# Compressed scores head by head, with query parts of the next group between them

### What does this kernel compute?

```python
sc = jnp.einsum("bhgqd,bhnd->bhgqn", qb, kc).astype(f32)
pc = masked_softmax(sc, cmp_end[None, :] <= t[:, None], -1)
o_c = jnp.einsum("bhgqn,bhnd->bhgqd", pc.astype(vc.dtype), vc)
...
ps = masked_softmax(ssel, ms[:, :, None], (-2, -1))
o_s = jnp.einsum("bhgqnk,bhqnkd->bhgqd", ps.astype(vg.dtype), vg)
...
pw = masked_softmax(sw, mw, -1)
o_w = jnp.einsum("bhgqk,bhkd->bhgqd", pw.astype(vwb.dtype), vwb)
...
o = gb[..., 0:1] * o_c + gb[..., 1:2] * o_s + gb[..., 2:3] * o_w
```

### Which lines change?

Three edits. The compressed scores are computed head by head instead of token tile by token tile; behind each of the first three heads stands a query part of the next group (k = 0, 1, 2), and the wait for the split queries is per head from head 2 on. In step 1 three query parts (k = 3, 4, 5) come ahead of the turn of the compressed unit; steps 2 and 3 have one part each instead of two, and the steps from 5 on keep theirs. The clearings of the accumulators for the second to fourth modulation vector move from ahead of the multiply-adds of steps 0, 8 and 16 to behind those of steps 1, 9 and 17.

```diff
--- before.py
+++ after.py
@@ -483,8 +483,6 @@
             if h == 0:
                 dve.wait_ge(*s.loaded[t % s.n_ring].at(16 * (t // s.n_ring + 1)))
                 if k == 0:
-                    if j + 1 < s.j1 - s.j0:
-                        ada_clear(dve, s, j + 1)
                     dve.wait_ge(*s.bias_in.at(16 * (j + 1)))
                 if t:
                     dve.wait_ge(*s.mac.at(t))
@@ -2457,16 +2455,20 @@
             if u >= 3:
                 pe.wait_ge(att_exp, u - 2)
             if is_cmp(u):
-                pe.wait_ge(q_lo, 4 * (g + 1))
+                pe.wait_ge(q_lo, 4 * g + 2)
                 nc.tensor.matmul(o[:], identb[:], causal_c[:].unsqueeze(2).to_broadcast([P, TT, GQA, 32]), start=True,
                                  stop=False, skip_group_check=True)
-                for i in range(TT):
-                    for h in range(GQA):
+                for h in range(GQA):
+                    if h >= 2:
+                        pe.wait_ge(q_lo, 4 * g + h + 1)
+                    for i in range(TT):
                         o_ = o[:, (i * GQA + h) * 32:(i * GQA + h + 1) * 32]
                         q = q2[:, g % 2, h, i * P:(i + 1) * P]
                         nc.tensor.matmul(o_, q, kc2_hi[:, g, :], start=False, stop=False, skip_group_check=True)
                         m = nc.tensor.matmul(o_, q, kc2_lo[:, g, :], start=False, stop=(i == TT - 1 and h == GQA - 1),
                                              skip_group_check=True)
+                    if g + 1 < NKV and h < GQA - 1:
+                        q_part_pe(pe, g + 1, 0, h)
             else:
                 for br, i, c0 in PIECES[kind]:
                     w = (i + 1) * P
@@ -2531,6 +2533,7 @@
                 return [2 * (s // NSG) + s % NSG // 10]
             return []
 
+        CLEAR_STEPS = (1, KD + 1, 2 * KD + 1)
         MOD_STEPS = (NSG - 1, 2 * NSG - 1, 3 * NSG - 1, 3 * NSG + 1)
         TAIL_STEP = 3 * NSG + 2
         O_STEPS = (36, 38, 40)
@@ -2585,6 +2588,8 @@
             elif kh == 1:
                 m.then_inc(wo.mm.sem, 1)
 
+        Q_PARTS = {1: (3, 4, 5), 2: (6,), 3: (7,), 5: (0, 1), 6: (2, 3), 7: (4, 5), 8: (6, 7)}
+
         def attention_pe(pe):
             pe.wait_ge(att_const, 8)
             pe.wait_ge(kv_v, 8)
@@ -2592,7 +2597,7 @@
             pe.wait_ge(vcz_made, 1 + GQA)
             for s in range(NS):
                 g, j = divmod(s, NSG)
-                q_parts = [2 * (j % 5) + k for k in range(2)] if g + 1 < NKV and j % 5 != 4 and j < 9 else []
+                q_parts = Q_PARTS.get(j, ()) if g + 1 < NKV else ()
                 for u in units_of(s):
                     scores_pe(pe, u)
                 if s >= TAIL_STEP:
@@ -2600,11 +2605,15 @@
                         turn_pe_unit(pe, u)
                 if s >= 2 and (s - 2) % NSG:
                     values_pe(pe, units_of(s - 2))
+                if j == 1:
+                    for k in q_parts:
+                        q_part_pe(pe, g + 1, 0, k)
                 if 1 <= s < TAIL_STEP:
                     for u in units_of(s - 1):
                         turn_pe_unit(pe, u)
-                for k in q_parts:
-                    q_part_pe(pe, g + 1, j // 5, k)
+                if j > 1:
+                    for k in q_parts:
+                        q_part_pe(pe, g + 1, j // 5, k)
                 if s in MOD_STEPS:
                     mod_sum_pe(pe, MOD_STEPS.index(s))
                 if s == EARLY_TILE:
@@ -2712,6 +2721,8 @@
                         recip_dve(dve, u)
                     if s < 4 * KD and j == 0:
                         mac_half_dve(dve, ada_b2, s, 1)
+                    if s in CLEAR_STEPS:
+                        ada_clear(dve, ada_b2, 1 + CLEAR_STEPS.index(s))
                 if g + 1 < NKV and j in (4, 9):
                     q_heads_dve(dve, g + 1, j // 5)
                 if s == 1:
```

### What does the profiler show before the change?

How to read it: one execution, slowest core, us unless ns; L and a number is a source line. 1 busy time by engine, 2 the same in 40 slices (tenths; PEclk the granted TensorE clock), 3 DMA queues, 4 the chain that set the end, 5 groups by cost and what they waited for, 6 DMA issues and landing times. The chain is left out here.

```text
span 1322.5 us, 19051 instructions
## 1 busy us (share of the span) xinstructions
PE 1217.0 (92%) x7036; PEld 941.2 (71%) x7036; DVE 1039.2 (79%) x1337; ACT 777.6 (59%) x1034; POOL 271.5 (21%) x324
## 2 busy tenths in 40 slices
PE   4999999599999999799988999988959999999996
PEld 3877777477777777649976777766747777777762
DVE  6788768789999998765765777753678999999976
ACT  3423224477777777734544656775247777777762
POOL 0122221200000000228103544545040000000022
PEclk7999999699999999999997999979979999999998
DMA  9878882599999999932943333250459999999973
GB/s 357 299 277 305 307 318 98 190 372 392 383 409 385 401 387 383 364 114 80 294 116 126 115 112 106 94 218 33 147 190 354 388 402 384 402 386 394 384 269 133
DMA packets 111955, 359.29 MB, mean 272 GB/s; under 512 B 8048, under 2 KB 16476, under 8 KB 111850
## 3 DMA queue, kind: packets, MB, share of 16 engines
q1 hardware_dynamic: 89992, 282.10, 58.1%
q0 software_dynamic: 17296, 60.38, 12.9%
q10 hardware_dynamic: 4594, 15.84, 2.9%
HBM read 329.94 MB, written 25.21 MB: 269 GB/s over the span
## 5 line engine op out<-in xcount | busy, mean ns | idle before, releaser
L1478 DVE TENSOR_TENSOR w_lo<-raw,w_hi 128x2048 fp32r<-128x2048 f32 x189 | 433.5, 2298 | 47.2 <-ACT w_hi L1472 45.3
L1472 ACT ACTIVATE w_hi<-raw 128x2048 fp32r<-128x2048 f32 x189 | 362.3, 1917 | 77.7 <-PE bank L247 76.8
L245 PE MATMUL bank<-w_lo,xe_hi 128*128 128x512 f32 x512 | 211.5, 413 | 1.1 <-DVE xe_lo L1435 1.1
L247 PE MATMUL bank<-w_hi,xe_hi 128*128 128x512 f32 x512 | 204.0, 398 | 0.0
L246 PE MATMUL bank<-w_hi,xe_lo 128*128 128x512 f32 x512 | 203.7, 398 | 0.0
L235 ACT ACTIVATE w_hi<-raw 128x2048 fp32r<-128x2048 f32 x37 | 70.6, 1910 | 111.3 <-PE bank L247 87.0
L1376 POOL DMA_INDIRECT xg<-scratch_u,tok x32 | 32.0, 1000 | 477.2 <-PE bank L1397 444.9
L245 PE MATMUL bank<-u_lo,w_hi 128*128 128x512 f32 x288 | 121.0, 420 | 5.2 <-DVE u_lo L409 3.2
L245 PEld LDWEIGHTS bank<-w_lo,xe_hi 128*128 128x128 f32 x512 | 97.3, 190 | 30.5 <-issue 7.0
L246 PE MATMUL bank<-u_hi,w_lo 128*128 128x512 f32 x288 | 117.0, 406 | 0.0
L247 PE MATMUL bank<-u_hi,w_hi 128*128 128x512 f32 x288 | 116.9, 406 | 0.0
(11 more groups left out here) (352 smaller groups left out, 2253.5 us busy)
## 6 DMA issues: line engine op xcount, KB each, us to landing
raw<-in_w_gu_dram SPq DMA_DIRECT2D x128, 1024.0 KB, 7.8
raw<-in_w_down_dram SPq DMA_DIRECT2D x64, 1024.0 KB, 6.8
ada<-in_ada_w_dram POOLq DMA_DIRECT2D x48, 512.0 KB, 5.6
ada<-in_ada_w_dram SPq DMA_DIRECT2D x32, 512.0 KB, 3.8
scratch_y<-ye ACTq DMA_DIRECT2D x30, 512.0 KB, 7.4
raw<-in_conv_w_in_dram SPq DMA_DIRECT2D x12, 1024.0 KB, 14.3
mod_w<-in_ada_w_dram SPq DMA_DIRECT2D x8, 1024.0 KB, 14.0
raw<-in_w_kv_dram SPq DMA_DIRECT2D x6, 1024.0 KB, 7.7
```

Source lines behind the costliest of these rows:

```text
L245: nc.tensor.matmul(o, lh, rl, start=start, stop=False)
L247: return nc.tensor.matmul(o, lh, rh, start=False, stop=stop)
L1472: nc.scalar.activation(w_hi[:, hslot, :], raw[:, slot, :], ACT.Copy).then_inc(hi_done, 1)
L1478: nc.vector.tensor_tensor(w_lo[:, slot, :], raw[:, slot, :], w_hi[:, hslot, :].bitcast(F32), ALU.subtract).then_inc(lo_done, 1)
```

### What were the times without the change?

| what | value |
|---|---|
| median of 3 runs | 1327.55 us |
| the profiled execution: its time, its span | 1324.23 us, 1322.5 us |
| busy over the span: PE, PEld, DVE, ACT, POOL | 92%, 71%, 79%, 59%, 21% |
| mean granted TensorE clock over the span | 0.96 of full |
| compressed scores start (L2461), groups 0 and 1 | 700.54 us, 755.17 us |
| compressed scores of group 1, last matmul (L2468) | starts at 758.97 us |
| clearing of an accumulator (L458) in step 0 of group 0 | 709.45 us, 0.91 us long |

### What happened to the run time?

The kernel now needs 0.65% more time.

The changed kernel takes 1334.99 us, the median of 16 runs (1328.91 to 1340.97); the kernel before, run beside it, takes 1325.72 us (16 runs, 1319.23 to 1331.17). The ratio is 1.0065, with a 95% interval of 1.0050 to 1.0081: slower by 9 us. The profiled execution has a span of 1336.2 us, where that of the kernel before has 1322.5 us, so the two traces differ by 13.7 us, somewhat more than the medians.

A forecast was written before the change was run, and what follows sets the result against it. The prediction took TensorE, busy nearly all the time in attention, to set the pace. Clock 9 plus idle 3, minus stall 3.6 and emptier steps 1.5, gave 7 us faster: 1320.5 us, range 1312 to 1327.

The forecast's parts named there:

- with a 512-column query part behind each of three heads I expect most of this to go, say 9 of 11.5 us: Compressed scores, groups 0 to 2: mixing in full-width query matmuls wins back 9 of 11.5 us lost to slow clock.
- the strongest way to the other side: Groups 1 and 2: new stall keeps clock low, delays softmax, loses 5 us more than gained; 1330 us, no own chance.
- The wait itself: Behind head 0 in groups 1 and 2: TensorE stalls for ScalarE's modulation row copy, 1.8 us twice, 3.6 us lost.
- The idle in group 0: Group 0: shorter waits for last query heads (2.2 us) and first scaled probabilities (2.0 us), plus moved clearing; 3 us gained.
- The emptier steps: Steps 2 and 3: fewer query parts leave less to cover the softmax chain; 0.5 us a group, 1.5 us lost.

### Why was the prediction wrong?

The prediction was 7 us faster, 1312 to 1327 us; the kernel came out 9 us slower, outside the range.

**The main cause.** In groups 1 and 2 the first query part, now behind head 0 of the compressed scores, waits until ScalarE has copied the modulation row out of bank 7. TensorE idles for 2.74 and 1.83 us in the middle of small matmuls, and the granted clock is 0.67 and 0.66 of full over the 21.0 and 20.0 us up to the turn of the compressed probabilities. With the row copies alone moved ahead of the exponentials in ScalarE's queue, the kernel took 1321.66 us instead of 1334.99 us, and its ratio to the kernel before went from 1.0065 to 0.9990, about 10 us. With the wait alone added to the kernel before, that became slower by 0.93% (0.61 to 1.24%), as much as the whole change or more.

**The step that failed: "with a 512-column query part behind each of three heads I expect most of this to go, say 9 of 11.5 us".** The step was to take away the time lost to a slow clock. That held for group 0, where nothing waits: the window from the scores to the turn went from 0.61 to 1.00 of full clock and from 13.1 us (behind 2.2 us of idle) to 11.0 us. Whether the mixed parts did this or the idle ahead of the scores, which also went, no run parts. In groups 1 and 2 the clock loss doubled and more: by window length times missing clock it was 3.4 us and 1.7 us before, and about 7 us each after. The prediction priced the wait and the clock apart, though the wait stands in the very stretch that the clock term was to heal. It named this as the strongest way to the other side (the stall keeps the clock low), but priced it at 1330 us and left that outside its range; the kernel came out 5 us above even that.

How wait and clock hang together shows when the same delay is filled with repeated 512-column mask matmuls. The clock stayed at 1.00, and the stretch of group 1 took 15.4 us; it takes 21.0 us with the idle and 12.8 us with neither. So about 2.6 us are the delay and 5.6 us the clock. That kernel took 1327.14 us, 1.0042 of the kernel before (1.0016 to 1.0068), an interval that overlaps that of the changed kernel, so the times alone do not settle it; its median clock over the whole execution was 0.967, against 0.961.

The page "TensorE: Matmul & The Clock Gate" of the Trainium skill says, in its section "What's actually happening", that the clock is gated by how busy TensorE has been recently, and in "HAM oscillation" it describes a kernel in which waits for DMA between short bursts of matmuls make each next burst start at half clock. The waits of that kernel were longer than those here. The traces agree in kind: 0.67 with the idle of 2.74 us, 1.00 with matmuls in its place. A busy share of 100% in the profile did not keep the clock up either: the old batch of 32-column matmuls, 12.00 of 12.00 and 10.50 of 10.50 us busy, was granted 0.72 and 0.84.

**The wait itself: 1.8 us twice foreseen, 2.74 and 1.83 us measured.** The mechanism and the place were right. Group 1 was a little worse, since TensorE came to the scores 0.9 us earlier and ScalarE did not.

**The idle in group 0: a gain of 3 us foreseen, none measured.** From the end of the query projections to the scores of group 1, before and after:

```profile
698.33:755.17 56.84, 50.90 (x433) 40.46 (x434) 41.45 (x118) 33.11 (x88) 24.37 (x29) 0.88 0.36 115
...
700.24:754.29 54.05, 46.09 (x435) 36.21 (x435) 40.86 (x116) 32.09 (x84) 25.39 (x29) 0.97 0.39 123
```

TensorE's idle time grew from 5.9 to 8.0 us; its busy time fell by 4.8 us, for the same matmuls ran at 0.97 instead of 0.88 of full clock. So the 2.8 us that group 0 gives in these two traces all come from the clock. The five other traces agree: with the old order in group 0 TensorE is busy for 50.7 to 50.9 us and idle for 5.9 to 7.2 us, with the new one busy for 46.0 to 47.6 us and idle for 6.8 to 8.0 us. Part of this is a sum counted twice: the prediction took the missing clock over the whole 24.00 us of its window, 6.7 us, though TensorE was busy for 19.47 us of them, and then counted the idle again.

The wait for the last query heads (2.2 us) went, as foreseen. The wait for the scaled probabilities did not shrink by half, it went from 2.0 to 1.9 us: the parts ahead of the turn fill time, but with the faster batch TensorE also arrives earlier. Then a wait of 4.0 us for GpSimd appeared in step 2. It was hidden before, when TensorE had two query parts there at half clock. The timelines of VectorE and GpSimd in step 1 of group 0, kernel after:

```profile
712.38 5.06 POOL L2745 TENSOR_SCALAR prob<-prob,rsum,gates 128x512 f32<-128x512 f32 x2 [1.20 <-DVE rsum L2709]
...
713.16 0.91 DVE L458 MEMSET acc<- 128x1024 f32 x1 [0.16 <-issue]
713.98 2.23 DVE L240 TENSOR_TENSOR w_lo<-raw,w_hi 128x2048 fp32r<-128x2048 f32 x1
```

And the kernel before:

```profile
714.77 4.12 POOL L2734 TENSOR_SCALAR prob<-prob,rsum,gates 128x512 f32<-128x512 f32 x2 [1.21 <-DVE rsum L2700]
...
715.30 2.27 DVE L240 TENSOR_TENSOR w_lo<-raw,w_hi 128x2048 fp32r<-128x2048 f32 x1
```

The same two scalings take 1.95 us in other steps. Beside the subtraction they take 4.12 us, and 5.06 us with the clearing put in front of it. In both traces they end 1.2 to 1.3 us behind the subtraction, and the clearing of 0.91 us puts that end back. The prediction counted the moved clearing as a gain and did not ask what it lands beside. In group 1 another of the moved clearings does give something: a wait of 1.56 us for GpSimd, behind the clearing in its old place, is gone. With the clearings alone moved, the kernel before stayed as it was (ratio 1.0001, 0.9978 to 1.0025), so the sum of these is within 3 us either way.

**The emptier steps: 0.5 us a group foreseen, about 2 us measured.** Four parts, 2.8 us of TensorE work, left the steps behind the turn, and in group 2 these became 0.8 us shorter (39.3 to 38.5 us). In group 1 they became 2.8 us shorter, but 1.9 us of this also come when the order of groups 1 and 2 is left as before. That the softmax chain sets these steps once they have few parts in them is argued from this; in both groups TensorE has new short waits there for ScalarE, of up to 0.91 us. Even without the wait and at full clock, mixing costs 3.0 us a group in groups 1 and 2 (51.3 against 48.3 us). So the change gains only in group 0 and by the one clearing: with the new order in group 0 alone and the clearings moved, the kernel took 1315.67 us, 0.53% less than the kernel before (0.25 to 0.82%).

### What carries over to other kernels?

When work is moved up in one engine's order, list every wait that it brings along, and look in the trace where the engine that satisfies each one is at that time: here the waited-for copies were 1.2 us of work at the end of ScalarE's queue, and putting them first gave back about 10 us. A short idle of TensorE beside thin matmuls is to be priced with the clock that it may take down: here 2.6 us of delay cost about 5.6 us more in clock. Moving filler work from one place to another gains only if the place it leaves gets shorter by as much; here steps that lost 2.8 us of it became 0.8 us shorter. And when an instruction is moved out of one chain, look at what it lands beside.

### What did the runs show of the hardware?

The clock of a batch of thin matmuls is not fixed by the code of that stretch. The same 32 matmuls of 32 columns, with the same two query parts behind them, were granted 0.72 and 0.84 at the starts of groups 1 and 2 in the trace of the kernel before, 0.84 and 1.00 in that of the kernel with the new order in group 0 alone, and 0.72 and 1.00 in that of the kernel with only the clearings moved. The stretches took 12.0 and 10.5, 10.5 and 9.0, and 12.1 and 9.0 us; a difference of a few microseconds between two single traces should not be put down to an edit.

Two of GpSimd's scalings of 128x512 from and to SBUF take 1.95 us in other steps and 4.12 us beside a subtraction of 2.27 us on VectorE. A clearing alone does not stretch them: in the kernel after, the two that start at 795.77 us take 1.95 us though VectorE clears an accumulator from 796.64 us on, and four more traces show the same. Why they take 5.06 us when the clearing stands right in front of the subtraction stays open. The page "SBUF — State Buffer" of the Trainium skill, in the section "SBUF: two separate sides", says that VectorE and GpSimd share a pair of ports as an exclusive lock, held for a whole instruction by whichever starts first, and that a VectorE operation with two SBUF inputs takes it against a GpSimd operation that reads SBUF. For the subtraction the size agrees, 2.2 us more. The order does not: the scalings started at 714.77 us, 0.53 us ahead of the subtraction, and it is they that were stretched, while the subtraction took its usual time (2.27 us, and 2.23 us in the kernel after).
